# Layer 1's input projection opened with the values, one token tile at a time, in a two-layer trunk

## The edit

- The tile of the first half of v is loaded ahead of those of u, and layer 1's projection opens with it. Token tile 0 is turned, its eight chunks are split by themselves and its matmuls begin; token tile 1 is turned after the first four chunks. `keep_busy` there goes from 6 and 4 to 14 and 6. Banks and order of the copies follow.
- The last two half-tiles of the down projection are taken together for each output bank, and the last one's `lsplit_used` signal comes with the last bank.
- In layer 0's attention `keep_busy` goes from 3 to 1 (three times) and from 9 to 3 (three times).
- In the mLSTM heads the variance goes from VectorE to GpSimd and the scaling by the head's norm from VectorE to ScalarE, and the denominator takes two operations in place of three.
- The final norm multiplies tile 1 by the gain ahead of its root, and scales its two halves on VectorE and ScalarE. The clearing of a scratch area on GpSimd waits until layer 1's first norm is done.

```diff
         front.append([(wide(l1_w_in, c0, TILE), 0, TILE)])
+    front.insert(len(front) - 6, front.pop(len(front) - 4))
...
     T_U = T_DOWN + DOWNS
-    T_V1, T_O1, T_QK1, T_OUT1 = T_U + 2, T_U + 4, T_U + 6, T_U + 7
+    T_QK1, T_OUT1 = T_U + 6, T_U + 7
...
         fin_ready = sem("fin_ready")
+        xg_last = ye[0:P, :]
...
             expert(r, base + (NE // 2 - 1), 1, NE - 1, True)
+        def turned_tile(t, k):
+            return ps[4 + t + 2 * (k // 4)][:, (k % 4) * P:(k % 4 + 1) * P]
...
                 sp.wait_ge(fin_ready, t + 1)
+                if t == 1:
+                    sp.wait_ge(sq_done, TT * 5 + 1)
...
             zeros = hT[:, 0:4, :].rearrange("p a b -> p (a b)")
+            pool.wait_ge(xn_ready, 2 * 3)
...
             for h in range(H):
+                pool.wait_ge(hsq_ready, TT * h + TT)
+                pool.tensor_scalar(S3(32)[:, :, h], S3(31)[:, :, h], 1.0 / P, EPS, ALU.mult, ALU.add).then_inc(hvar_ready, 1)
...
             norm_squares(2)
-            norm_hi(2)
+            for t in range(TT):
+                for k in range(KD):
+                    if k % 4 == 0:
+                        act.wait_ge(xT_ready, 4 * 2 + 2 * t + k // 4 + 1)
+                    act.activation(n_hi[2][:, k, t * P:(t + 1) * P], turned_tile(t, k), ACT.Copy,
+                                   scale=prm[:, G_NORM[2] + k:G_NORM[2] + k + 1]).then_inc(nhi_ready, 1)
...
                 hi(N_IN1 + n + SPLITS - 1)
-                if n < 4:
-                    act.wait_ge(u1_ready, n + 1)
-                    act.activation(upad1[:, 2 * n:2 * n + 2, PAD1:PAD1 + T],
-                                   ps[1 + n][:, :].rearrange("p (a b) -> p a b", a=2), ACT.Copy).then_inc(u1_copied, 1)
-                if n == 4:
+                if 2 <= n < 6:
+                    c = n - 2
+                    act.wait_ge(u1_ready, c + 1)
+                    act.activation(upad1[:, 2 * c:2 * c + 2, PAD1:PAD1 + T],
+                                   ps[3 + c][:, :].rearrange("p (a b) -> p a b", a=2), ACT.Copy).then_inc(u1_copied, 1)
+                if n == 5:
                     log_sigmoid_part(1, 11, 12, 13)
-                if n in (5, 7):
-                    for m in (n - 5, n - 4):
+                if n in (1, 7):
+                    for m in (n // 3, n // 3 + 1):
...
                         act.activation(v_aug[:, t, 4 * half:4 * half + 4, 0:P],
-                                       ps[(5, 6, 7, 1)[m]][:, :].rearrange("p (h d) -> p h d", h=4), ACT.Copy).then_inc(v1_copied, 1)
-                if n == 8:
+                                       ps[(1, 2, 7, 1)[m]][:, :].rearrange("p (h d) -> p h d", h=4), ACT.Copy).then_inc(v1_copied, 1)
+                if n == 10:
...
-            for h in range(H + 2):
+            for h in range(H + 3):
...
                     heads_hi(1)
-                if h >= 2:
+                if h >= 3:
+                    act.wait_ge(hrstd_ready, h - 2)
+                    for t in range(TT):
+                        v = hc[:, t, (h - 3) * P:(h - 2) * P]
+                        act.activation(v, v, ACT.Copy, scale=S3(33)[:, t, h - 3:h - 2]).then_inc(hn_ready, 1)
+                if 2 <= h < H + 2:
...
             norm_squares(4)
+            act.wait_ge(moe_done, 5)
+            act.wait_ge(rstd_ready, TT * 4 + 2)
+            act.activation(xn[:, 1, 512:1024], xg_last[:, 512:1024], ACT.Copy, scale=ss[:, 2, 1:2]).then_inc(sq_done, 1)
...
             norm_rows(2, 1)
-            norm_lo(2)
+            for t in range(TT):
+                for k in range(KD):
+                    if k % 4 == 0:
+                        dve.wait_ge(nhi_ready, KD * (2 + t) + k + 4)
+                    cols = slice(t * P, (t + 1) * P)
+                    dve.scalar_tensor_tensor(out=n_lo[:, k, cols], in0=turned_tile(t, k), scalar=prm[:, G_NORM[2] + k:G_NORM[2] + k + 1],
+                                             in1=n_hi[2][:, k, cols].bitcast(F32), op0=ALU.mult, op1=ALU.subtract).then_inc(nlo_ready, 1)
...
                     lo(N_IN1 + n + SPLITS - 1)
-                if n == 1:
+                if n == 3:
                     dve.wait_ge(gateT_ready, 2)
                     dve.tensor_copy(gateT[:, :], ps[0][0:4 * H, 128:128 + T]).then_inc(gateT_copied, 1)
-                if n == 3:
+                if n == 5:
...
                         dve.wait_ge(u1_copied, c + 1)
-                if 4 <= n < 8:
-                    conv1_taps(KD * TAPS1 * (n - 4) // 4, KD * TAPS1 * (n - 3) // 4)
-                if n == 5:
+                if n == 6:
                     log_f(1, 10, 13, 14)
+                if 6 <= n < 10:
+                    conv1_taps(KD * TAPS1 * (n - 6) // 4, KD * TAPS1 * (n - 5) // 4)
...
             dve.wait_ge(og_ready, 4)
-            for i in range(H + 3):
+            for i in range(H + 1):
...
                     nq = o[:, :, P]
-                    link(dve.tensor_copy(S3(22)[:, :, h], nq))
-                    link(dve.scalar_tensor_tensor(out=S3(23)[:, :, h], in0=S3(22)[:, :, h], scalar=-1.0, in1=S3(22)[:, :, h],
+                    link(dve.scalar_tensor_tensor(out=S3(23)[:, :, h], in0=nq, scalar=-1.0, in1=S3(21)[:, :, h],
                                                   op0=ALU.mult, op1=ALU.max))
-                    link(dve.tensor_tensor(S3(24)[:, :, h], S3(23)[:, :, h], S3(21)[:, :, h], ALU.max))
+                    link(dve.tensor_tensor(S3(24)[:, :, h], nq, S3(23)[:, :, h], ALU.max))
...
                                                  in1=og[:, t, cols], op0=ALU.mult, op1=ALU.mult).then_inc(hc_ready, 1)
-                if 2 <= i < H + 2:
-                    h = i - 2
-                    dve.wait_ge(hsq_ready, TT * h + TT)
-                    dve.tensor_scalar(S3(32)[:, :, h], S3(31)[:, :, h], 1.0 / P, EPS, ALU.mult, ALU.add).then_inc(hvar_ready, 1)
-                if i >= 3:
-                    h = i - 3
-                    dve.wait_ge(hrstd_ready, h + 1)
-                    for t in range(TT):
-                        v = hc[:, t, h * P:(h + 1) * P]
-                        dve.tensor_scalar(v, v, S3(33)[:, t, h:h + 1], None, ALU.mult).then_inc(hn_ready, 1)
...
             dve.wait_ge(gfin_in, 16)
-            norm_scale(4)
+            norm_var(4, 0)
+            dve.wait_ge(moe_done, 4)
+            dve.tensor_tensor(xg_last, xres[:, 1, :], gfin[:, :], ALU.mult).then_inc(moe_done, 1)
+            norm_var(4, 1)
+            dve.wait_ge(rstd_ready, TT * 4 + 1)
+            dve.scalar_tensor_tensor(out=xn[:, 0, :], in0=xres[:, 0, :], scalar=ss[:, 2, 0:1], in1=gfin[:, :],
+                                     op0=ALU.mult, op1=ALU.mult).then_inc(fin_ready, 1)
+            dve.wait_ge(rstd_ready, TT * 4 + 2)
+            dve.wait_ge(moe_done, 5)
+            dve.tensor_scalar(xn[:, 1, 0:512], xg_last[:, 0:512], ss[:, 2, 1:2], None, ALU.mult).then_inc(fin_ready, 1)
...
                         pe.wait_ge(res_added, 4 * (i - 1) + 1)
-                        keep_busy(((6, 4), (0, 3))[i == 3][t], (0, 0, 0, 1)[i])
+                        keep_busy(((0, 0), (6, 4), (15, 4), (0, 3))[i][t], (0, 0, 0, 1)[i])
...
                 if 1 <= i < 7:
-                    keep_busy(3 if i < 4 else 9, 3)
+                    keep_busy(1 if i < 4 else 3, 3)
...
                 half_feature(n, ps[m % 4], 1, m == 0).then_inc((gate_ready, up_ready)[m % 2], 1)
-            for n in range(N_DOWN, N_IN1):
+            def down_part(n, m):
+                w = [l_w[:, n % SPLITS, part, :].rearrange("p (k n) -> p k n", k=2) for part in range(2)]
+                half, t = m // 2, m % 2
+                begun = None
+                for kk in range(2):
+                    f = 2 * (n - N_DOWN) + kk
+                    cols = slice(half * 512, (half + 1) * 512)
+                    first, last = three(ps[4 + m][:, :], ([v[:, f, t * P:(t + 1) * P] for v in (hid_hi, hid_lo)],
+                                                          [v[:, kk, cols] for v in w]), f == 0, f == NF - 1)
+                    begun = begun or first
+                return begun, last
+            for n in range(N_DOWN, N_IN1 - 2):
                 pe.wait_ge(hidlo_ready, n - N_DOWN + 1)
                 pe.wait_ge(llo_ready, n + 1)
-                w = [l_w[:, n % SPLITS, part, :].rearrange("p (k n) -> p k n", k=2) for part in range(2)]
                 for m in (0, 2, 1, 3):
-                    half, t = m // 2, m % 2
-                    for kk in range(2):
-                        f = 2 * (n - N_DOWN) + kk
-                        cols = slice(half * 512, (half + 1) * 512)
-                        first, last = three(ps[4 + m][:, :], ([v[:, f, t * P:(t + 1) * P] for v in (hid_hi, hid_lo)],
-                                                              [v[:, kk, cols] for v in w]), f == 0, f == NF - 1)
-                        if m == 0 and kk == 0:
-                            first.then_inc(lsplit_used, 1)
-                    if n == N_IN1 - 1:
```

(57 more changed lines are left out.)

## What the kernel has to compute

```python
# T = 256 tokens, D = 1024; everything float32
def trunk(x):
    x = x + even_mixer(rms_norm(x, g0))          # layer 0: forgetting attention (8 heads x 64) + causal depthwise conv, width 31
    x = x + swiglu(rms_norm(x, g1))              # dense, D_FF = 2816
    x = x + odd_mixer(rms_norm(x, g2))           # layer 1: mLSTM, 8 heads x 128
    x = x + moe_swiglu(rms_norm(x, g3))          # top 2 of 8 experts, D_FF_EXPERT = 3584
    return rms_norm(x, g_final)

def odd_mixer(h, ...):
    u, v, o, i_pre, f_pre = split(h @ w_in)      # 1024 + 1024 + 1024 + 8 + 8 columns
    u = silu(causal_depthwise_conv(u, conv_w, conv_b))            # width 4
    q, k = u @ wq_head, (u @ wk_head) * 128 ** -0.5               # per head
    h_tilde = mlstm_chunkwise(q, k, v, log_i, log_f)              # num / max(|nq|, exp(-m)) per token
    hc = rms_norm(sigmoid(o) * h_tilde, hnorm_g)                  # per head
    return hc @ w_out
```

## The kernel as it stood

| what | value |
|---|---|
| time, median of 3 runs (lowest, highest) | 1453.27 us (1453.11, 1454.23) |
| the profiled execution: its own time / its span | 1455.25 us / 1453.5 us |
| TensorE matmuls busy (share of span) | 1420.7 us (98%) |
| VectorE, ScalarE, GpSimd busy | 1143.2 us, 938.9 us, 71.2 us |
| granted TensorE clock over the span | 0.996 |

### One profiled run, no edit

One profiled execution on the slowest core, in us unless ns is written; L12 is line 12 of the kernel. 1 busy time (PEld: TensorE's weight loads), 2 busy tenths in 40 slices (PEclk: granted clock), 3 DMA queues, 4 the chain that ended last, 5 costly groups with the idle time before them and its releaser, 6 DMA issues.

```text
span 1453.5 us, 18001 instructions
## 1 busy us (share of the span) xinstructions
PE 1420.7 (98%) x7384; PEld 1203.4 (83%) x7384; DVE 1143.2 (79%) x955; ACT 938.9 (65%) x840; POOL 71.2 (5%) x96
## 2 busy tenths in 40 slices
PE   7999999999999999999999999999999999999997
PEld 6977999988887788888888888888888888888885
DVE  5895555544756888888898898888888889888996
ACT  4434444334554677877777777787787777777774
POOL 6000000003001100000000000000000000001300
PEclk9999999999999999999999999999999999999999
DMA  8621555458633899999999999999999999999990
GB/s 275 220 64 59 163 185 174 176 180 314 239 136 124 315 412 402 381 405 376 368 387 379 376 377 383 386 362 394 375 375 398 375 382 367 384 387 363 410 349 31
DMA packets 156770, 443.54 MB, mean 305 GB/s; under 512 B 7840, under 2 KB 44920, under 8 KB 156680
## 3 DMA queue, kind: packets, MB, share of 16 engines
q1 hardware_dynamic: 152040, 425.47, 77.5%
q0 software_dynamic: 4496, 16.32, 2.9%
q10 hardware_dynamic: 144, 0.52, 0.1%
HBM read 427.02 MB, written 15.27 MB: 304 GB/s over the span
## 4 chain that ended last, share of the span: by engine, by line
PE 94%; DVE 3%; ACT 1%; issue 1%; DMA 1%; SPq 0%; POOL 0%; POOLq 0%; DVEq 0%; ACTq 0%
PE bank L1937 21%; PE bank L1917 14%; PE bank L1920 14%; PE bank L1913 14%; PE bank L1584 8%; PE bank L1586 8%; PE bank L1585 8%; PE bank L1949 2%; PE bank L1513 1%; PE bank L1695 1%; PE bank L1666 1%; DMA ring<-in_l_w_in_dram 1%; DVE l_w L1063 0%; PE bank L1881 0%; ACT l_w L771 0%
## 5 line engine op out<-in xcount | busy, mean ns | idle before, releaser
L1370 DVE TENSOR_TENSOR w_lo<-ring,w_hi 128x2048 fp32r<-128x2048 f32 x336 | 767.7, 2290 | 105.8 <-ACT w_hi L945 58.0
L945 ACT ACTIVATE w_hi<-ring 128x2048 fp32r<-128x2048 f32 x336 | 634.7, 1914 | 80.2 <-PE bank L1937 41.3
L1913 PE MATMUL bank<-w_hi,x_hi 128*128 128x512 f32 x896 | 244.6, 395 | 0.0
L1917 PE MATMUL bank<-w_hi,x_lo 128*128 128x512 f32 x896 | 240.1, 390 | 0.4 <-DVE x_lo L1428 0.4
L1920 PE MATMUL bank<-w_lo,x_hi 128*128 128x512 f32 x896 | 239.7, 389 | 0.0
L1063 DVE TENSOR_TENSOR l_w<-ring,l_w 128x2048 fp32r<-128x2048 f32 x62 | 142.2, 2294 | 115.3 <-ACT l_w L771 115.1
L1917 PEld LDWEIGHTS bank<-w_hi,x_lo 128*128 128x128 f32 x896 | 168.1, 188 | 36.7 <-DVE x_lo L1428 0.9
L1920 PEld LDWEIGHTS bank<-w_lo,x_hi 128*128 128x128 f32 x896 | 168.2, 188 | 35.3
L1913 PEld LDWEIGHTS bank<-w_hi,x_hi 128*128 128x128 f32 x896 | 164.5, 188 | 31.3
L771 ACT ACTIVATE l_w<-ring 128x2048 fp32r<-128x2048 f32 x62 | 118.5, 1913 | 68.0 <-PE bank L1584 54.7
L1584 PE MATMUL bank<-n_hi,l_w 128*128 128x256 f32 x544 | 152.7, 281 | 2.3 <-DVE n_lo L1055 1.1
(11 more groups left out here) (310 smaller groups left out, 1325.7 us busy)
## 6 DMA issues: line engine op xcount, KB each, us to landing
ring<-in_l_e_gate_dram SPq DMA_DIRECT2D x56, 2048.0 KB, 10.4
ring<-in_l_e_up_dram SPq DMA_DIRECT2D x56, 2048.0 KB, 10.5
ring<-in_l_e_down_dram SPq DMA_DIRECT2D x56, 2048.0 KB, 11.2
ring<-in_l_w_in_dram SPq DMA_DIRECT2D x12, 1024.0 KB, 8.1
ring<-in_l_w_gate_dram SPq DMA_DIRECT2D x11, 1024.0 KB, 5.3
ring<-in_l_w_up_dram SPq DMA_DIRECT2D x11, 1024.0 KB, 7.8
ring<-in_l_w_in_dram SPq DMA_DIRECT2D x5, 2048.0 KB, 9.1
ring<-in_l_w_down_dram SPq DMA_DIRECT2D x5, 2048.0 KB, 8.0
```

The source lines that it names most:

```text
L945: act.activation(split_view(w_hi, u), unit_view(s, u), ACT.Copy).then_inc(hi_ready, 1)
L1370: dve.tensor_tensor(split_view(w_lo, u), unit_view(s, u), split_view(w_hi, u).bitcast(F32), ALU.subtract).then_inc(lo_ready, 1)
L1913: pe.matmul(o, x_hi[:, k, :], w[0][:, kk, :], start=(k == 0), stop=False)
L1917: pe.matmul(o, x_lo[:, k, :], w[0][:, kk, :], start=False, stop=False)
```

## A guess before measuring

The prediction took TensorE, 98% busy but partly with filler, as the bound. Its terms, -3.7, +2.5, -2.0, -0.8 and -0.2 us, summed to -4.2 us: 1449.1 us, range 1446.0 to 1452.2.

## Timing with the edit

Slower: a run takes 0.69% more time than it did.

| what | before | after |
|---|---|---|
| time, median of 6 runs (lowest, highest) | 1453.68 us (1453.11, 1454.67) | 1463.33 us (1461.06, 1467.56) |
| ratio after / before (95% interval) | | 1.0069 (1.0059 to 1.0079) |
| the profiled execution: its own time / its span | 1455.25 / 1453.5 us | 1462.03 / 1460.3 us |
| granted TensorE clock over the span | 0.996 | 0.994 |

The change made the kernel 9.65 us slower.

What follows compares the result with a forecast made beforehand.

Steps and rivals of the forecast that it cites:

- case for a slower kernel: Whole kernel: late adds cost full 3.8 us, slow fillers +3, attention only -1, heads no gain; about 1458 us.
- The convolution's later place: Layer 1's convolution taps, placed later: forecast -0.2 us, with no reason given.
- Layer 0's attention: 24 fillers removed, worth at most 5.3 us; with VectorE's wait for its last tap as new limit, -3.7 us.
- The entry of layer 1: Layer 1's start: residual adds about 3.8 us later, mostly given back by splitting one token tile alone; +2.5 us.
- The mLSTM heads: VectorE gives up about 0.7 of 2.2 us a head; a GpSimd and ScalarE round keeps some 2.1; -2.0 us.
- The final norm: Kernel's end: last scaling of 1.29 us halved, its product taken ahead; -0.8 us.

## Afterwards

### Why the prediction was wrong

**The main cause.** The change makes TensorE wait at three new places. At two of them short work that TensorE needs stands behind long work in VectorE's program; at the third the fillers are gone that kept TensorE's clock up. Together they cost about 10.4 us: with all three taken back and the rest of the change kept, the kernel took 1452.96 us against 1463.33, beside 1453.43 for the kernel before. Taken back one by one, the late residual adds at the entry of layer 1 gave 5.3 us (1458.05 us without them), the late copies of the gates' running sums 4.2 us (1459.18 us), and the thin fillers of layer 0's attention 2.5 us (1460.87 us). The forecast was 1449.1 us, 4.2 us faster; the kernel came out 9.65 us slower, and four of the forecast's five terms were better on paper than on the chip. Even its case for a slower kernel, about 1458 us, was 5 us short: it had no term for the copies and still counted a gain in the attention.

**The convolution's later place, forecast at -0.2 us, was the step with no sight of the cost: +3.2 us in that stage of the trace.** The taps of layer 1's convolution were moved two half-tiles later on VectorE, and the forecast named nothing that stands behind them. Two small copies stand there in VectorE's program, and TensorE needs those ahead of the next half of its projection. It waited 2.96 us for two copies of 0.16 us. With the copies moved ahead of the last eight taps the wait was gone and the kernel 4.2 us faster, 3.1 us of it visible in this stage of the trace. The wait can cost more than its length: in the profiled changed kernel the clock stayed at 1.00 behind it, but with the down projection's last half-tiles back in their old order it was 0.56 for 6.8 us behind the same wait, and the stage took 77.4 us instead of 74.7.

**Layer 0's attention, forecast at -3.7 us, had the wrong sign: +2.6 us.** With only the fillers cut in the kernel before, it took 1455.82 us against 1453.25. The forecast took the fillers as time on the way, with VectorE as the next limit. That is half right. Up to head 4 VectorE was the limit already: it came to that head's maximum at 102.20 us, where it came at 102.07 with the fillers. Only at the last head did they hold it up, and without them it found that maximum at 113.70 us instead of 115.42, so 1.7 us were won. The step that failed is the cost of the clock, which the sum put at nothing. In the kernel with only this cut the clock was 0.74 from 108 to 121 us, and what follows the last maximum took 11.3 instead of 9.7 us, so the gain was gone when layer 0's output projection began (125.04 against 125.07 us). In the whole change TensorE was busy 6.57 of 9.4 us and then ran for 10.2 us at a granted clock of 0.51, its lower level; with the fillers put back it was 1.00 there, and the output projection began 2.4 us sooner. All five profiled kernels with thin fillers had such a fall, and none of the three with the full ones. The forecast named this as a danger, but even there it still counted a gain of 1 us, and gave a slower kernel a chance of 0.06. That the 2.6 us by the medians are the clock's is in part argued: the clocks over the span were 0.992 to 0.996 with thin fillers and 0.996 to 0.999 without the cut, but the two profiled executions came out level in this stage, and the one of before had a slow stretch of its own just ahead of it (0.83 from 80 to 90 us); with full fillers and no such stretch, in another kernel, the output projection began at 123.70 us. The Trainium skill ("TensorE: Matmul & The Clock Gate", "What's actually happening") says that a gate passes half or all of the 2.4 GHz pulses according to how busy the engine has been of late; the trace agrees, with 0.51 behind the thin stretch and 1.00 at the same place with the fillers in.

**The entry of layer 1, forecast at +2.5 us, was right in mechanism, and its size came out partly by luck: +2.4 us.** The forecast read that the last half-tile's room is freed late, that its low part then delays the adds by 3.8 us, that TensorE would stand idle for some 3.5 us and that the fillers might run slow. In the trace the adds start 4.1 us later against the down projection's end, the idle is 3.79 us, and the fillers take 5.02 instead of 3.29 us. But the forecast had the turn and split of one token tile give back most of the loss, where half came back, and its case for a slower kernel had slow fillers cost 3 us, where they took 1.7 us longer and only 0.7 of that lay on the way. In the traces the late adds put the first matmul 4.8 us later (11.1 us behind the down projection's end instead of 6.3), and the rest of the change at this place gives back 2.4 of them (6.3 instead of the 8.7 of before). Both the old order of the down projection and an order on VectorE with the adds ahead of that low part (1458.89 us) remove most of the loss.

**The mLSTM heads, forecast at -2.0 us, gave -0.7 us** (19.2 us from the first head to the output projection before, 18.5 after). The term was mis-sized: TensorE was busy 15.9 of the 19.2 us before, so the forecast asked for most of its 3.3 us of idle time, and 2.4 us of that are left. Its longest wait there went from 1.56 us, for VectorE, to 1.18 us, for ScalarE. The work that VectorE gave up came back as a round from ScalarE through GpSimd and back to ScalarE; that this round is what limits the gain was not tested.

**The final norm, forecast at -0.8 us, gave +0.4 us in its stage.** The arithmetic does end 0.7 us sooner. The step left out was the transfer: with the two token tiles of the output issued 0.5 us apart instead of 2 us, the last transfer of 512 KB landed after 3.5 us instead of 2.6. No run tested this apart from the rest.

**The rest.** Without the three losses, what remains is 0.5 us faster than before by the medians, with a ratio of 0.9991 (0.9982 to 1.0001). By the profiles it starts layer 1's projection 2.3 us sooner and the experts 2.7 us sooner, and both executions began layer 0's output projection at 125.1 us, so the difference arose behind it. But the profiled execution of before was itself 1.6 us above its median, and the medians bear out only the 0.5 us. How much each part of what is left brings was not measured.

### What to carry to other kernels

When work is moved in an engine's program, look at what stands behind it, not only at who reads its result: two copies of 0.16 us behind eight taps made TensorE wait 3 us, and four adds behind one weight split cost 5. Ask of a filler matmul two things before cutting it: whether the engine that sets the pace would come sooner without it (here only at the last head, by 1.7 us), and what a clock at half speed behind the thinner stretch costs (here as much or more). When the signal that frees a buffer moves, follow it through every engine that waits on it to the next thing on its list.

### What the runs showed of the hardware

- A wait or a thin stretch on TensorE can set the clock for what follows. Behind a wait of 2.2 us and thin work the granted clock fell to 0.51 for 10.2 us in the changed kernel. Behind the 3.79 us wait, 14 fillers took 5.02 us; with no wait before them, 3.29 us.
- Whether the clock falls, and for how long, differs between executions at the same place. With thin attention fillers the profiled executions had 10.2 us at the lower level in the changed kernel and 6.8 us in the kernel before. Behind the same wait of 2.96 us in layer 1's projection, the clock over the next 6.8 us was 1.00 in the changed kernel and 0.56 in the one with the half-tiles in turn.
- Two output transfers of 512 KB issued 0.5 us apart landed after 2.7 and 3.5 us, and after 2.6 us each when issued 2 us apart.
